# Expert gate and up products as two phases with whole-row loads, and identity products in TensorE's waits

### Which function is being tuned?

```python
for li in range(DEPTH):                                   # 2
    m = modulation(c, w_ada[li], b_ada[li])               # 6 vectors of 1024
    h = adaln(rmsnorm(y, g_pre_mix[li]), m[0], m[1])
    u = h @ w_in[li]                                      # (128, 1024) @ (1024, 2560)
    ...                                                   # attention, out-projection, residual
    h = adaln(rmsnorm(y, g_pre_ffn[li]), m[3], m[4])
    # moe_ffn: sigmoid router, top 8 of 64, then
    hid = silu(einsum('td,edf->tef', t, w_gate)) * einsum('td,edf->tef', t, w_up)   # D 1024, F 256
    routed = einsum('tef,efd->td', hid * gates[:, :, None], w_down)
    y = y + m[5] * rmsnorm(routed + shared, g_post_ffn[li])
```

### What does the change do?

Gate and up become two phases of one visit, eight row steps of 256 columns each, with a semaphore for each phase's loads and one for each phase's end. Every gate and up load is a whole 1 MB matrix. Loads for a visit are issued as all gates, all ups, all downs, and are counted per visit, no longer per slot. A helper `busy` issues f32 products of the identity with itself, 256 columns, into a bank that is not in use; it is called ahead of waits around the norms, the first adaLN vectors and the in-projection. Two semaphores of the extra gathers are shared by both layers.

```diff
-        def load_expert(sp, l, k, expert, names, half=None):
+        def load_expert(sp, l, k, expert, name, t):
...
+            a, n, done = {"w_gate": (0, GU // 2, "gate_in"), "w_up": (GU // 2, GU // 2, "up_in"),
+                          "w_down": (GU, FT * D, "dn_in")}[name]
+            src = io[name][l, bass.ds(expert, 1), :, :].rearrange("e (p j) n -> p (e j n)", p=P)
+            sp.dma_start(W[:, at + a:at + a + n], src).then_inc(L[l][f"{done}{round_of(t)[1]}"], 16)
...
                         for k in ks:
...
-                            if k in HALVED_AT:
-                                freed("gu_half", q * 2 + (2 + HALVED_AT.index(k)))
-                                load_expert(sp, l, k, experts[k], ("w_gate", "w_up"), 0)
+                            if k in before:
+                                freed("gate_mm", q * 3 + before[k])
+                            load_expert(sp, l, k, experts[k], "w_gate", b + 1)
+                        for k in ks:
                             if k in before:
                                 freed("gu_mm", q * 3 + before[k])
-                            load_expert(sp, l, k, experts[k], ("w_gate", "w_up"), 1 if k in HALVED_AT else None)
+                            load_expert(sp, l, k, experts[k], "w_up", b + 1)
...
+            def busy(times, bank):
+
+                for _ in range(times):
+                    mm(PS[:, bank, 0:2 * P].rearrange("p (a n) -> p a n", a=2), ident, ident.unsqueeze(1).to_broadcast([P, 2, P]),
+                       start=True, stop=True, skip_group_check=True)
...
-            def modulate(vector, bank):
+            def modulate(vector, bank, busy_first=0):
...
                 for what in halves(vector):
+                    busy(busy_first, 4)
                     w = use_block(pe, None, what).rearrange("p (j n) -> p j n", n=D)
...
-                modulate((0, k), 5 + k)
+                modulate((0, k), 5 + k, 4)
+            busy(2, 7)
...
                     modulate(FIRST_VECTOR[l], 5)
+                    busy(4, 6)
                     pe.wait_ge(resid, 2 * NG * l)
                 columns_of(l)
                 if l:
+                    busy(1, 6)
...
+                busy(11 if l else 9, 7)
                 for n in range(5):
...
+                busy(6, 1)
                 pe.wait_ge(resid, NG * (2 * l + 1))
                 pe.wait_ge(mod_ready, started[0])
                 spread(l, 5, (4, 5, 6, 7))
+                busy(4, 1)
...
+                pe.wait_ge(router_in, 32 * (l + 1))
+                pe.wait_ge(bcast, BCAST * (4 * l + 4))
+                busy(3, 4)
                 hT_wait(3 * l + 2, 0)
...
-                    for j in range(KT):
-                        for a, z, e in tiles:
-                            last = mm(PS[a:z, 4, :].rearrange("p (a n) -> p a n", a=2), xgT[:, (b + 1) % 3, j, a:z], w[e][:, :, j, :],
-                                      start=j == 0, stop=j == KT - 1, tile_position=(0, a), skip_group_check=True)
-                        if halves_out and j == KT // 2 - 1:
-                            last.then_inc(S["gu_half"], 1)
...
-                    last.then_inc(S["gu_mm"], 1)
+                    for half, done in enumerate(("gate_mm", "gu_mm")):
+                        if half:
+                            pe.wait_ge(S[f"up_in{b}"], loads)
+                        for j in range(KT):
+                            for a, z, e in tiles:
+                                last = mm(PS[a:z, 4, half * F:(half + 1) * F], xgT[:, (b + 1) % 3, j, a:z], w[e][:, half, j, :],
+                                          start=j == 0, stop=j == KT - 1, tile_position=(0, a), skip_group_check=True)
+                            if j == KT - 1:
+                                last.then_inc(S[done], 1)
```

More of the change, by code:

```diff
@@ L55 @@
 BIGS, SMALLS, TOPS_AT = (6, 9), (7, 8, 10, 11, 13, 15), (12, 14)
-HALVED, HALVED_AT = (4, 5, 6, 8, 9, 10, 13), (4, 7)
-HALF_BY = {0: 1, 1: 2, 2: 3, 3: 4, 4: 5}
 ROUNDS = (N_EXP - 16) // 8
@@ L301, in program @@
         x_hi, x_low = sem("x_hi"), sem("x_low")
+        extra_mm, extra_ready = sem("extra_mm"), sem("extra_ready")
         rlog_mm, sT_ready, s_mm, s_ready, mask_ready, rank_mm = sem("rlog_mm"), sem("sT_ready"), sem("s_mm"), sem("s_ready"), sem("mask_ready"), sem("rank_mm")
@@ L309, in program @@
         cleared = sem("cleared")
-        LOOP = ("picked", "ga_a", "ga_d", "ga_c", "xg_a", "xg_d", "gu_half", "ga_x", "xg_x", "gu_mm", "silu_done", "hid_done", "ht_mm", "hidT_done",
+        LOOP = ("picked", "ga_a", "ga_d", "ga_c", "xg_a", "xg_d", "gate_mm", "gu_mm", "silu_done", "hid_done", "ht_mm", "hidT_done",
                 "put_mm", "slots_done", "down_mm", "yhi_done", "ylo_done",
-                "gu_in0", "gu_in1", "gu_in2", "gu_in3", "dn_in0", "dn_in1", "dn_in2", "dn_in3")
+                "gate_in0", "gate_in1", "gate_in2", "up_in0", "up_in1", "up_in2", "dn_in0", "dn_in1", "dn_in2")
         L = [{n: sem(f"{n}_{l}") for n in LOOP} for l in range(DEPTH)]
@@ L347, in visit_of, with loaded_by, loaded_in_round @@
             return ROUND[b][0], tuple(8 * q + k for k in ROUND[b][1])
[L349 to L361, removed]
+        def loaded_by(t):
+            return 16 * sum(len(ns) for _, ns in [visit_of(m) for m in range(t % 3, t + 1, 3)])
+        def loaded_in_round(q, b):
+            t = 3 * FIRST_ROUND + 1 + b
+            slope = loaded_by(t + 3) - loaded_by(t)
+            return of_round(q, slope, loaded_by(t) - FIRST_ROUND * slope)
         def use_block(engine, layer, what):
@@ L467, in _ @@
                     block_done(sp, last - RING + 3 * b)
-                    load_expert(sp, l, 2 * b, 2 * b, ("w_gate", "w_up"))
+                    load_expert(sp, l, 2 * b, 2 * b, "w_gate", b)
+                    load_expert(sp, l, 2 * b, 2 * b, "w_up", b)
                     block_done(sp, last - RING + 3 * b + 1)
-                    load_expert(sp, l, 2 * b + 1, 2 * b + 1, ("w_gate",))
+                    load_expert(sp, l, 2 * b + 1, 2 * b + 1, "w_gate", b)
                     block_done(sp, last - RING + 3 * b + 2)
-                    load_expert(sp, l, 2 * b + 1, 2 * b + 1, ("w_up",))
-                    load_expert(sp, l, 2 * b, 2 * b, ("w_down",))
-                    load_expert(sp, l, 2 * b + 1, 2 * b + 1, ("w_down",))
+                    load_expert(sp, l, 2 * b + 1, 2 * b + 1, "w_up", b)
+                    load_expert(sp, l, 2 * b, 2 * b, "w_down", b)
+                    load_expert(sp, l, 2 * b + 1, 2 * b + 1, "w_down", b)
                 def expert_of(position):
@@ L485, in _ @@
                 for a in range(SLOTS, 16, 2):
[L486 to L499, removed]
+                    pair = (a, a + 1)
+                    for name, by in (("w_gate", "gate_mm"), ("w_up", "gu_mm")):
+                        for n in pair:
+                            freed(by, user[n - SLOTS] + 1)
+                            load_expert(sp, l, n, experts[n], name, user[n])
                     if a == SLOTS:
@@ L508, in _ @@
                         freed("down_mm", 2 * (user[n - SLOTS] + 1))
-                        load_expert(sp, l, n, experts[n], ("w_down",))
+                        load_expert(sp, l, n, experts[n], "w_down", user[n])
                     if a == SLOTS:
@@ L533, in _ @@
                                 freed("down_mm", q * 6 + 2 * before[k])
-                            load_expert(sp, l, k, experts[k], ("w_down",))
+                            load_expert(sp, l, k, experts[k], "w_down", b + 1)
             for g, name in enumerate(("y_prompt", "y_sample")):
@@ L892, in _ @@
                     transpose_rows(g, 2 * g, "t (p j) -> t j p")
+                pe.wait_ge(router_in, 32 * (l + 1))
+                pe.wait_ge(bcast, BCAST * (4 * l + 4))
+                busy(3, 4)
                 hT_wait(3 * l + 2, 0)
                 hT_wait(3 * l + 2, 1)
-                pe.wait_ge(router_in, 32 * (l + 1))
-                pe.wait_ge(bcast, BCAST * (4 * l + 4))
                 for j in range(KT):
@@ L994, in scatter, with visit @@
                                    start=first and part == 0, stop=False, skip_group_check=True)
-                def visit(q, b, form, ns, loads, halves_out, extra=(), inside={}):
+                def visit(q, b, form, ns, loads, extra=(), inside={}):
                     t, tiles, first = of_round(q, 3, b + 1), TILES[form], q == -1 if type(q) is int else False
-                    for n, (gu_in, _) in zip(ns, loads):
-                        pe.wait_ge(S[f"gu_in{n % SLOTS}"], gu_in)
+                    pe.wait_ge(S[f"gate_in{b}"], loads)
                     pe.wait_ge(S["xg_a"], t + 1)
@@ L1006, in visit @@
                     w = [gu_of(l, n) for n in ns]
-                    for j in range(KT):
-                        for a, z, e in tiles:
-                            last = mm(PS[a:z, 4, :].rearrange("p (a n) -> p a n", a=2), xgT[:, (b + 1) % 3, j, a:z], w[e][:, :, j, :],
```

(29 more changed lines are left out.)

### What did one profiled run look like?

The page is one execution under the profiler, slowest core; times in us unless marked ns, Lnnn a source line. Parts: engine busy times, 40 slices in busy tenths (PEclk is TensorE's granted clock), DMA queues, the critical chain, the costliest instruction groups (busy, mean ns, idle before and its releaser), DMA issues.

```text
span 1364.2 us, 20687 instructions
## 1 busy us (share of the span) xinstructions
PE 1145.5 (84%) x7444; PEld 603.7 (44%) x7444; DVE 439.6 (32%) x1216; ACT 302.4 (22%) x566; POOL 69.3 (5%) x85
## 2 busy tenths in 40 slices
PE   4898989899788886978889987998978888886877
PEld 2675744444333332323348775444423333332323
DVE  0645474222122212212246465622122122212213
ACT  1524532111111111101144364211111111111102
POOL 0220010000000000000033002000000000000000
PEclk9899989999888888989899998999989889988989
DMA  9789587999999999999993947599999999999993
GB/s 365 257 329 399 207 340 292 388 377 416 418 408 409 415 402 421 406 421 419 418 399 135 371 168 312 205 403 391 386 421 399 418 412 418 420 418 421 407 421 158
DMA packets 97254, 497.52 MB, mean 365 GB/s; under 512 B 8944, under 2 KB 8944, under 8 KB 57008
## 3 DMA queue, kind: packets, MB, share of 16 engines
q1 hardware_dynamic: 95360, 491.48, 89.8%
q0 software_dynamic: 1840, 5.31, 1.0%
HBM read 494.14 MB, written 2.62 MB: 364 GB/s over the span
## 4 chain that ended last, share of the span: by engine, by line
PE 64%; DMA 24%; issue 4%; SPq 3%; ACT 2%; DVE 2%; POOL 1%; DVEq 0%; ACTq 0%
PE PS L1009 29%; DMA weights<-in_w_up 21%; PE PS L803 11%; PE PS L1052 7%; PE PS L977 4%; PE PS L993 3%; PE PS L948 2%; SPq L416 2%; DMA weights<-in_w_ada 2%; DMA weights<-in_w_in 1%; PE PS L824 1%; PE PS L970 1%; PE PS L899 1%; SPq L456 1%; ACT weights_split L1140 1%
## 5 line engine op out<-in xcount | busy, mean ns | idle before, releaser
L1009 PE MATMUL PS<-weights,gathered 128*32 128x512 f32 (+1 forms) x2624 | 405.6, 679 | 149.8 <-DMA weights<-in_w_up 125.7
L1009 PEld LDWEIGHTS PS<-weights,gathered 128*32 128x32 f32 (+1 forms) x2624 | 121.5, 129 | 428.0 <-issue 351.0
L1745 DVE SCALAR_TENSOR_TENSOR hidden<-PS,slot_gate,silu 128x256 f32<-128x256 f32 x50 | 24.1, 483 | 508.3 <-ACT silu L1271 508.3
L1052 PE MATMUL PS<-weights,hiddenT 128*32 128x512 f32 (+1 forms) x1312 | 185.4, 601 | 0.7 <-DVE gathered L1750 0.7
L1271 ACT ACTIVATE silu<-PS 128x256 f32<-128x256 f32 x50 | 19.3, 385 | 533.2 <-PE PS L1009 533.2
L977 PEld LDWEIGHTS PS<-pick_rows,x_parts 128*128 128x128 f32 x640 | 102.7, 188 | 42.4 <-issue 42.2
L803 PE MATMUL PS<-weights_split,hT_high 128*128 128x512 f32 x448 | 111.3, 403 | 9.6 <-ACT hT_high L1121 7.1
L977 PE MATMUL PS<-pick_rows,x_parts 128*128 128x384 f32 (+2 forms) x640 | 119.1, 335 | 0.0
L1291 ACT ACTIVATE y_hi<-PS 128x512 fp32r<-128x512 f32 x100 | 59.7, 597 | 226.2 <-PE PS L1052 226.2
L803 PEld LDWEIGHTS PS<-weights_split,hT_high 128*128 128x128 f32 x448 | 85.6, 194 | 31.7 <-issue 13.2
L1758 DVE TENSOR_TENSOR y_lo<-PS,y_hi 128x512 fp32r<-128x512 f32 x100 | 69.2, 692 | 81.0 <-ACT y_hi L1291 81.0
(11 more groups left out here) (271 smaller groups left out, 908.7 us busy)
## 6 DMA issues: line engine op xcount, KB each, us to landing
weights<-in_w_down SPq DMA_DIRECT2D x128, 1024.0 KB, 11.4
weights<-in_w_gate SPq DMA_DIRECT2D x90, 1024.0 KB, 10.4
weights<-in_w_up SPq DMA_DIRECT2D x90, 1024.0 KB, 12.4
weights<-in_w_ada SPq DMA_DIRECT2D x24, 2048.0 KB, 13.1
weights<-in_w_gate SPq DMA_DIRECT2D x76, 512.0 KB, 7.0
weights<-in_w_up SPq DMA_DIRECT2D x76, 512.0 KB, 7.9
weights<-in_w_in SPq DMA_DIRECT2D x9, 2048.0 KB, 11.1
weights<-in_w_out SPq DMA_DIRECT2D x4, 2048.0 KB, 15.8
```

What stands on the lines that cost most here:

```text
L1009: last = mm(PS[a:z, 4, :].rearrange("p (a n) -> p a n", a=2), xgT[:, (b + 1) % 3, j, a:z], w[e][:, :, j, :], start=j == 0, stop=j == KT - ...
L1052: last = mm(PS[a:z, bank, :], hidT[:, j, a:z], w[e][:, j, n * HALF:(n + 1) * HALF], start=j == 0, stop=j == FT - 1, tile_position=(0, a), ...
```

### What were the times without the change?

| what | value |
|---|---|
| median of 3 runs (lowest, highest) | 1371.51 us (1365.7, 1371.97) |
| the profiled execution's own time | 1365.96 us |
| its span in the profile | 1364.2 us |
| TensorE busy; mean granted clock | 1145.5 us (84%); 0.929 |
| DMA read | 494.14 MB, 364 GB/s over the span |
| chain that ended last, largest shares | TensorE 64%, DMA 24% |
| TensorE's wait for `in_w_up` ahead of the gate and up products | 125.7 us, 24 times |

### What was predicted before the run?

The prediction took the DMA as the limit in the expert loop (share 1.01 at 417 GB/s). From 1371.5 us it took 10 for the loop ends and 2 for the fillers: 1360 us, range 1346 to 1371.

### Did it help?

New time over old: 0.9735, so faster.

| what | before | after |
|---|---|---|
| median of 4 runs each (lowest, highest), us | 1371.74 (1365.7, 1373.64) | 1333.99 (1333.63, 1336.02) |
| ratio to before, 95% interval | | 0.9735 (0.9703 to 0.9767) |
| span of the profiled execution, us | 1364.2 | 1334.2 |
| TensorE busy, mean granted clock | 1145.5 us, 0.929 | 1159.8 us, 0.960 |
| chain that ended last | TensorE 64%, DMA 24% | TensorE 49%, DMA 43% |

The kernel is faster by 37.8 us in the medians and by 30.0 us between the two profiles; the profiled execution of before, at 1365.96 us, lies at the low end of its runs, which scatter over 8 us where those of after scatter over 2.4. The stages are compared with the two profiles.

What follows compares the result with a forecast made beforehand.

Steps and rivals of the forecast that it cites:

- the same expert weights must pass: Middle of the expert loop: DMA is the limit, so an earlier TensorE phase only waits elsewhere; no gain counted.
- fillers: Identity products ahead of waits raise the clock: of some 8 us for both layers, 5 paid back, 2 kept.
- whole rows: Expert loads: whole rows may help a little where 512 KB halves were used; counted as nothing.
- the ends of the loops: Last visit waiting for `in_w_up`: gate half runs inside the wait; 9.57 less some 4.5, about 5 us per layer.
- the strongest way to a slower kernel: Half-clock fillers overrun waits by 3 to 4 us; ups behind later gates starve DMA; about 1379 us; slower 0.11.
- The overrun: Fillers of some 0.45 us outlast idle time: eleven, 5 us against 2.17 (layer 1); four, 1.8 against 0.56 (transposes).
- Layer 0's router: Router's 16 records of 256 columns, 5.33 us against 3.66 for an equal sequence: 1.7 us gain per layer from fillers.
- two phases of 256 columns: Expert visits: two phases cost about 7.3 us, no more than one phase of 512 columns.

### Why was the prediction wrong?

The prediction was 1360 us with a range from 1346 to 1371; measured were 1333.99.

**The step that failed: the same expert weights must pass, so in the middle of the loop a phase that starts earlier only waits elsewhere.** It took a DMA share of 1.01 for a queue that can't go faster, and counted nothing for the visits but their end. The visits gave 25.5 of the 30.0 us between the two profiles, and only 7.2 of that (3.6 in each layer) lie at their ends. The other 18.3 us were put at nothing: 7.6 came out of four regular rounds of three visits, where the DMA moves 422 GB/s instead of 413, and 10.7 out of the visits ahead of them, in layer 0 at 406 GB/s instead of 394. In the rounds the stream of before had holes of some 6 us, in three of the four rounds looked at, with down to 283 GB/s in a step of 2 us; with the change there are none. The share hides them: in that hole it stayed at 0.90 and more.

**The main cause is the overlap of the gate phase with the landing of the ups.** With the changed kernel made to wait for the ups ahead of the gate phase, and nothing else changed, the kernel took 1357.64 us instead of 1333.99, the visits 482.3 and 483.2 us instead of 471.6, and holes came back (262 GB/s in one step of 2 us, 416 in the mean). That is 22.3 of the 25.5 us of the visits, and most of what was won in each part of them. With the gate loads held back to the end of the up phase as well, the overlap is worth still more, 90.1 us: 1437.07 us without it, 1346.95 with it. How it works: behind the landing of the ups of a visit of three experts, both phases need 8.5 to 10.0 us (layer 0's rounds, before and with the overlap taken out), the up phase alone 3.7 to 6.3. The buffers of ups and downs are given back sooner by that difference, those of the gates before the ups have landed at all, and the gates of the next round go out 15.4 us after that landing; it was 19.1 in the kernel before, and 18.7 with the overlap taken out. So more loads are in flight, that is, issued and not yet landed: from 400 to 640 us it was 2 MB or less for 16.6 us before, for 21.1 us without the overlap, and never with the change. That a hole comes of so little in flight is inferred from these times; no view shows the queue of each DMA engine.

If the parts add, 23.7 us of overlap, 6.2 of fillers and some 4.4 of whole rows (both below) are 34 of the 37.8 us; the kernel before scatters by 8. The prediction had the direction right by its two terms, the ends of the loops and the fillers, which measured 7.2 and 6.2 us; the larger part of the gain it did not have.

**The early gate loads matter through the overlap.** Gate loads held back to the end of the up phase of the visit that had their slot cost 13.0 us (1346.95), with a lower rate in the first visits of a layer; in the rounds it stayed at 422 GB/s. Without the overlap, gate loads at the end of the gate phase are worth 79 us: 1437.07 against 1357.64.

**The new order of the loads (all gates of a visit, all ups, all downs) is no gain by itself.** The prediction named ups queued behind a later expert's gate as part of the strongest way to a slower kernel. Such a kernel exists: without overlap and with late gate loads it took 1437.07 us, 5.2% over before, and there two gates went out 15.3 us apart with both ups behind them. But with late gate loads and the overlap kept they did so over 13.3 us, and the rate stayed at 422 GB/s. In the rounds the order costs only together with the late release of the buffers.

**Whole rows: counted as nothing, worth something.** With all gate and up loads in halves of 512 KB, at the same moments, the changed kernel took 1348.76 us at 414 GB/s, with no holes. By the number of half loads that the kernel before had (152 of 512) this is some 4.4 us of the gain, an estimate. Whole rows alone in the kernel before made it slower, 1381.37 us, and 2 MB or less were in flight for 25.5 instead of 16.6 us: its halves had also gone out half a visit sooner.

**The end of the loops: right mechanism, size off.** Forecast were 5 us per layer; measured are 3.6 (32.7 us from the last waiting visit's landing to the end of the loop before, 29.1 after). The gate half did move into the wait, but the up half took 6.24 us, not some 4.5: the granted clock was 0.50 from 653 to 657 us, after a wait of 3.81 us, and with the clock at 1.00 the same number of records took 3.66.

**The fillers: 2 us forecast for both layers, 6.2 measured** (1340.19 without them against 1333.99), 4.1 of them in the stages' own times. The overrun was there, but smaller: layer 1's in-projection starts 1.3 us later, where 2.8 had been reckoned, and its first sixteen records win 1.5 back; the rest is gain around the norms and layer 1's router (3.64 us instead of 5.33). Layer 0's router, counted with 1.7 us of gain, took 3.64 without the fillers too.

**What held:** two phases of 256 columns cost TensorE next to nothing more than one of 512, 7.34 against 7.09 us, as the rows of the adaLN products of before had shown (64 records of 256 columns in 3.66 us).

### What carries over to other kernels?

A DMA share of 1 in a window of 150 us doesn't prove that the DMA can't go faster: read GB/s in short slices against the best slice, and look for holes that repeat with the loop. Where loads wait for buffers, count the work between the last landing and the release of the buffer; whatever of it can run on the parts that land first comes off that time. Here that was worth 23.7 us, with a queue that ran low otherwise. In one queue, a load that waits for a later visit's release holds all behind it; with the overlap that cost no rate in the rounds here (13.3 us of holding, 422 GB/s), without it the rate was 389.

### What did the runs show of the hardware?

- DMA share and rate part ways: 0.91 with 283 GB/s, 1.11 with 389, 1.02 with 426.
- With two thirds of the expert bytes in 512 KB loads (4 KB per partition) the rate was 414 GB/s, with 1 MB loads (8 KB) 422, both without holes and with more than 2 MB in flight throughout.
- The same number of records (64 of 256 columns) took 3.66 or some 6.2 us, by the granted clock, and a wait of nearly the same length lowered it in one place and not in another. In the changed kernel's layer 0 the up half from 451.64 us, behind a wait of 3.52 us, took 6.29 us, with the clock first at 0.50, that is 1.2 GHz, and then back at 1.00, 2.4 GHz. In layer 1 the one from 1032.51 us, behind a wait of 3.51 us, took 3.66 us at 1.00 throughout (length, busy, clock, DMA share, GB/s):

```profile
451.64 6.29 PE L1010 MATMUL PS<-weights,gathered 128*32 128x256 f32 x64 [3.52 <-DMA weights<-in_w_up]
```

```profile
452.00:454.00 2.00, 2.00 (x24) 0.50 1.02 426
458.00:460.00 2.00, 2.00 (x12) 1.00 0.99 414
```

```profile
1032.51 3.66 PE L1010 MATMUL PS<-weights,gathered 128*32 128x256 f32 x64 [3.51 <-DMA weights<-in_w_up]
```

```profile
1030.00:1032.00 2.00, 0.00 (x0) 1.00 1.04 434
1032.00:1034.00 2.00, 1.49 (x28) 1.00 0.98 410
```
